# Linear attention's gate and output with tokens on partitions, in a hybrid pooling and attention trunk

**Profiler page.** The page is one execution under the profiler, slowest core; times in us unless marked ns, Lnnn a source line. Parts: engine busy times, 40 slices in busy tenths (PEclk is TensorE's granted clock), DMA queues, the critical chain, the costliest instruction groups (busy, mean ns, idle before and its releaser), DMA issues.

```text
span 1979.6 us, 53345 instructions; the slowest of 8 cores (1972.8 to 1979.6 us)
## 1 busy us (share of the span) xinstructions
PE 1876.3 (95%) x17762; PEld 1527.7 (77%) x17762; DVE 1312.7 (66%) x2263; ACT 1255.1 (63%) x2488; POOL 1004.0 (51%) x1142
## 2 busy tenths in 40 slices
PE   6799999979999999999989999998999999999994
PEld 4688888867777777777778988887777777777773
DVE  4665566787766666666765656657766666666776
ACT  4555455667666666667865455466776766666784
POOL 3448965775333333326573798557333233333454
PEclk8899999999999999999999999999999999999997
DMA  9422222321222213213131223232122122221012
GB/s 189 97 39 44 39 44 34 54 39 23 46 43 42 41 30 51 40 23 47 23 50 27 48 33 55 30 58 44 27 43 45 26 47 42 43 42 28 10 63 118
DMA packets 77848, 92.42 MB, mean 47 GB/s; under 512 B 42256, under 2 KB 44688, under 8 KB 75792
## 3 DMA queue, kind: packets, MB, share of 16 engines
q0 software_dynamic: 36576, 65.75, 21.4%
q1 hardware_dynamic: 41008, 23.25, 4.5%
HBM read 135.83 MB, written 8.39 MB: 73 GB/s over the span
## 4 chain that ended last, share of the span: by engine, by line
PE 84%; ACT 4%; DVE 4%; issue 3%; POOL 3%; DMA 1%; ACTq 0%; DVEq 0%; POOLq 0%
PE ps L352 21%; PE ps L315 20%; PE ps L419 11%; PE ps L332 10%; PE ps L439 10%; PE ps L461 3%; PE ps L368 3%; PE ps L479 3%; PE ps L476 1%; DMA W<-wpack 1%; DVE hnT L868 1%; PE ps L400 1%; PE ps L448 1%; POOL sqA L1095 1%; POOL SB L1157 1%
## 5 line engine op out<-in xcount | busy, mean ns | idle before, releaser
L352 PE MATMUL ps<-Y,W 128*128 128x256 bf16 (+2 forms) x4608 | 480.3, 263 | 22.0 <-POOL Y L1163 8.0
L315 PE MATMUL ps<-hnT,W 128*128 128x256 bf16 (+2 forms) x4608 | 482.3, 263 | 6.1 <-DVE Y L828 4.4
L352 PEld LDWEIGHTS ps<-Y,W 128*128 128x128 bf16 x4608 | 412.1, 99 | 66.6 <-issue 24.2
L315 PEld LDWEIGHTS ps<-hnT,W 128*128 128x128 bf16 x4608 | 414.4, 99 | 60.2 <-issue 10.2
L857 DVE TENSOR_TENSOR h<-h,ps 128x512 f32<-128x512 f32 (+2 forms) x576 | 342.0, 625 | 97.7 <-PE ps L352 91.5
L689 ACT ACTIVATE Sb<-S,el 128x512 bf16<-128x512 f32 x256 | 174.0, 718 | 226.8 <-DVE S L957 221.4
L1163 POOL TENSOR_TENSOR Y<-yt,rs 128x1024 bf16<-128x1024 f32 (+2 forms) x72 | 152.9, 2124 | 286.1 <-ACT rs L712 286.1
L419 PE MATMUL ps<-hnT,W 128*128 128x256 bf16 (+2 forms) x2304 | 252.8, 264 | 0.0
L1179 POOL TENSOR_TENSOR o2s<-o 128x256 f32<-128x256 bf16 (+1 forms) x132 | 86.5, 655 | 318.9 <-ACT o L700 318.5
L419 PEld LDWEIGHTS ps<-hnT,W 128*128 128x128 bf16 x2304 | 209.1, 99 | 44.6 <-issue 1.6
L332 PE MATMUL ps<-hnT,W 128*128 128x256 bf16 (+2 forms) x2304 | 239.4, 262 | 2.9 <-DVE hnT L868 2.3
(11 more groups left out here) (97 smaller groups left out, 2566.7 us busy)
## 6 DMA issues: line engine op xcount, KB each, us to landing
W<-wpack POOLq DMA_DIRECT2D x240, 256.0 KB, 4.9
out<-h SPq DMA_DIRECT2D x7, 1024.0 KB, 3.9
h<-x SPq DMA_DIRECT2D x5, 1024.0 KB, 10.7
kd<-ke SPq DMA_TRANSPOSE x144, 3.4
h<-x POOLq DMA_DIRECT2D x2, 1024.0 KB, 18.9
out<-h SPq DMA_DIRECT2D x2, 512.0 KB, 3.7
h<-x SPq DMA_DIRECT2D x1, 576.0 KB, 6.3
h<-x SPq DMA_DIRECT2D x1, 512.0 KB, 7.2
```

Source lines behind the costliest of these rows:

```text
L315: ins = h.matmul(pz[:, f, :], lhsT=w, rhs=hnT[:, kc, c0:c0 + n], start=kc == 0, stop=kc == 7)
L352: ins = h.matmul(po[:, f, :], lhsT=Wo[:, kc, (2 * gg + f) * 128:(2 * gg + f + 1) * 128], rhs=Y[t % 3][:, kc, lo:n], start=kc == 0, stop=kc ...
```

**Timings so far.**

| what | value |
|---|---|
| time, median of 3 | 1980.38 us (1980.32 to 1980.43) |
| the profiled execution's own time | 1981.44 us |
| its span, slowest core | 1979.6 us (cores 1972.8 to 1979.6) |
| TensorE busy | 1876.3 us (95%) |
| VectorE busy | 1312.7 us (66%) |
| ScalarE busy | 1255.1 us (63%) |
| GpSimd busy | 1004.0 us (51%) |
| chain that ended last | TensorE 84%, ScalarE 4%, VectorE 4%, issue 3%, GpSimd 3%, DMA 1% |

**Reference program.**

```python
def gla_mixer(h, w_in, w_gate2, b_gate, head_norm, w_out):
    proj = h @ w_in
    q, k, v, z, glr = jnp.split(
        proj, [GLA_DK_TOTAL, 2 * GLA_DK_TOTAL, 2 * GLA_DK_TOTAL + D_INNER, 2 * GLA_DK_TOTAL + 2 * D_INNER],
        axis=-1)
    log_a = jax.nn.log_sigmoid((glr @ w_gate2 + b_gate).astype(jnp.float32)) / GATE_TAU  # (B, L, DK_TOTAL)
    ...
    o = o.transpose(1, 0, 3, 2, 4).reshape(B, Lp, GLA_HEADS, GLA_DV)[:, pad:]
    o = o * lax.rsqrt(jnp.mean(o * o, axis=-1, keepdims=True) + EPS)   # per-head RMSNorm
    o = o.reshape(B, L, D_INNER) * head_norm.astype(jnp.float32)
    y = o.astype(h.dtype) * jax.nn.silu(z)
    return y @ w_out
```

**Modification.** For all blocks of a GLA head but the first (144 tokens), z is computed with tokens on partitions, in chunks of 128 tokens and 512 columns, and so is the core output. ScalarE's Square of the output adds up the row by itself (`accum_out`), and two passes over one element per partition give the inverse root. VectorE multiplies z by its sigmoid, GpSimd multiplies that by the head-norm row (loaded once a head, broadcast over partitions) in a later pass, and VectorE multiplies the core output by the inverse root and by this product. A DMA transpose brings the result back to channels on partitions for the output projection. VectorE applies the mask to the scores ahead of the gate. The first block stays as it was, with its `rows`, `row_a`, `row_b` and `scale_y`.

```diff
+def by_token(t):
+
+    return is_gla(t) and T[t][2] > 0
+
+
+def parts(t):
+
+    return 1 if by_token(t) and T[t][2] == NB - 1 else 2
...
+    def normed_late(t):
 
-    def rows_late(t):
-        return T[t][2] == 0
+        return is_gla(t) and not by_token(t)
...
+            if by_token(t):
+                Wz = Wt[s][2][:, :].rearrange("p (kc n) -> p kc n", kc=8)
+                for c, (o, m) in enumerate(CHUNKS[b]):
+                    if g == 0:
+                        h.wait_ge(*hn_done.at((li, b, 7)))
+                    bank(c, (sz_gated, (t, c)))
+                    for kc in range(8):
+                        ins = h.matmul(PS[c][:, :], lhsT=hnT[:, kc, c0 + o:c0 + o + m], rhs=Wz[:, kc, :], start=kc == 0, stop=kc == 7)
+                    ins.then_inc(*z_full.up((t, c)))
+                return
...
+            if by_token(t):
+                h.matmul(PS[5][:, :], lhsT=am[par][:, o:o + m], rhs=vb[gc % 3][:, :], start=True, stop=False)
+                for dc in range(2):
+                    ins = h.matmul(PS[5][:, :], lhsT=qe[par][:, dc, o:o + m], rhs=Sb[(gc + 1) % 2][dc][:, :], start=False, stop=dc == 1)
+                ins.then_inc(*core_full.up((t, c)))
+                return
...
-                if is_gla(t - 1) and not rows_late(t):
+                if normed_late(t - 1):
                     rows(t - 1)
                 att(t)
                 v(t, 0)
-                if is_gla(t - 1) and rows_late(t):
-                    rows(t - 1)
...
+            if by_token(t):
+                if normed_late(t - 1):
+                    h.wait_ge(*y_scaled.at(t - 1))
+                elif parts(t - 1) > c:
+                    h.wait_ge(*y_in[(t - 1) % 2][c].at(t - 1))
+                h.activation(out=yT[c][:, :], in_=PS[5][:, :], func=AF.Square, accum_out=ssq[:, c:c + 1]).then_inc(*o2_done.up((t, c)))
+                h.wait_ge(*o2_done.at((t, c)))
+                if parts(t - 1) > c and by_token(t - 1):
+                    h.wait_ge(*yt_done.at((t - 1, c)))
+                h.activation(out=rt[:, c:c + 1], in_=ssq[:, c:c + 1], func=AF.Ln, scale=1.0 / 512, bias=epsc[:, 0:1]).then_inc(*rt_step.up((t, c, 0)))
+                h.wait_ge(*rt_step.at((t, c, 0)))
+                h.activation(out=rt[:, c:c + 1], in_=rt[:, c:c + 1], func=AF.Exp, scale=-0.5).then_inc(*rt_step.up((t, c, 1)))
+                return
...
+            if by_token(t):
+                h.wait_ge(*sig_step.at((t, k, 2)))
+                s = sg[k][:, :, :].rearrange("p f m -> p (f m)")
+                h.tensor_tensor(out=s, in0=PS[k][:, :], in1=s, op=ALU.mult).then_inc(*sz_gated.up((t, k)))
+                return
...
+            if by_token(t):
+                h.wait_ge(*rt_step.at((t, c, 1)))
+                h.wait_ge(*sg_scaled.at((t, c)))
+                h.scalar_tensor_tensor(out=yT[c][:, :], in0=PS[5][:, :], scalar=rt[:, c:c + 1], in1=zt[c][:, :],
+                                       op0=ALU.mult, op1=ALU.mult).then_inc(*yt_done.up((t, c)))
+                return
...
+                mask(t)
                 gate_sz(t, 0)
-                mask(t)
...
+        def scale_sg(t, k):
+            if not by_token(t) or k >= parts(t):
+                return
+            s = sg[k][:, :, :].rearrange("p f m -> p (f m)")
+            h.wait_ge(*sz_gated.at((t, k)))
+            if T[t][2] == 1 and k == 0:
+                h.wait_ge(*hrow_in.at(t - 1))
+            if by_token(t - 1) and k < parts(t - 1):
+                h.wait_ge(*yt_done.at((t - 1, k)))
+            h.tensor_tensor(out=zt[k][:, :], in0=s, in1=hrow[:, :], op=ALU.mult).then_inc(*sg_scaled.up((t, k)))
...
-            if is_gla(t - 1):
+            if normed_late(t - 1):
                 scale_y(t - 1)
             load_weights(t)
+            if is_gla(t):
+                if T[t][2] == 0:
+                    if is_gla(t - 1):
+                        h.wait_ge(*sg_scaled.at((t - 1, 0)))
+                    h.dma_start(out=hrow[:], in_=hrowp[4 * (T[t][0] // 2) + T[t][1]]).then_inc(*hrow_in.up(t, 16))
+                for k in range(2):
+                    scale_sg(t, k)
...
+            if by_token(t):
+                h.wait_ge(*out_full.at((t - 3, 3)))
+                for c, (o, m) in enumerate(CHUNKS[T[t][2]]):
+                    h.wait_ge(*yt_done.at((t, c)))
+                    h.dma_start_transpose(out=Y[t % 3][:, :, o:o + m], in_=yT[c][:, :]).then_inc(*y_in[t % 2][c].up(t, 16))
```

More of the change, by code:

```diff
@@ L150, in program @@
     cst = dt("cst", [128, 512])
+    hrowp = dt("hrowp", [8, 128, 512])
     out = nc.dram_tensor("out", [128, 8 * SEQ], F32, kind="ExternalOutput").ap()
@@ L177, in program @@
     Y = [sb("Y%d" % i, [128, 4, 256], BF16) for i in range(3)]
+    hrow = sb("hrow", [128, 512], F32)
     arena = sb("arena", [128, ARENA // 4], F32)
@@ L194, in program @@
     SB = over("SB", 28032, F32, [128, 4, 272])
[L195 to L200, removed]
+    yt = over("yt", 23680, F32, [128, 4, 144])
+    yT = [over("yT%d" % i, 23680 + 1024 * i, BF16, [128, 512]) for i in range(2)]
+    o2 = over("o2", 25984, BF16, [128, 4, 128])
+    o2s = over("o2s", 27008, F32, [128, 2, 128])
+    rs = over("rs", 28032, F32, [128, 144])
+    os_ = over("os", 28608, BF16, [128, 144])
+    am = [over("am%d" % i, 28896 + 512 * i, BF16, [128, 256]) for i in range(2)]
+    zt = [over("zt%d" % i, 29920 + 1024 * i, BF16, [128, 512]) for i in range(2)]
+    ssq = over("ssq", 31968, F32, [128, 2])
+    rt = over("rt", 32000, F32, [128, 2])
     PS = [E(nc.psum_tensor("ps%d" % i, [128, 512], F32)) for i in range(8)]
@@ L226, in program @@
     kd_in = [[[signal("kd_in%d%d%d" % (p, dc, i)) for i in range(2)] for dc in range(2)] for p in range(2)]
+    y_in = [[signal("y_in%d%d" % (p, c)) for c in range(2)] for p in range(2)]
+    hrow_in, sg_scaled, rt_step = [signal(k) for k in ("hrow_in", "sg_scaled", "rt_step")]
     sums_end, sql_end = signal("sums_end"), signal("sql_end")
@@ L267, in kd_waits, with gate_used, outputs_in @@
         return kd_in[t % 2][dc][c if b == 0 else 0].at(t)
+    def gate_used(t, k):
+        if is_pool(t):
+            return y_gated.at((t, k))
+        u = t if k < parts(t) else t - 1
+        return sg_scaled.at((u, k)) if by_token(u) else sz_gated.at((u, 2 * k + 1))
+    def outputs_in(t):
+        return [y_in[t % 2][c].at(t) for c in range(len(CHUNKS[T[t][2]]))]
     GW = {"q": 0, "k": 1}
@@ L344, in outp @@
                     h.wait_ge(*w_in[s][2 if li % 2 == 0 else 3][q].at((ui, "o")))
-            h.wait_ge(*(f_step.at((t, "y")) if li % 2 == 0 else y_scaled.at(t)))
+            if by_token(t):
+                for landed in outputs_in(t):
+                    h.wait_ge(*landed)
+            else:
+                h.wait_ge(*(f_step.at((t, "y")) if li % 2 == 0 else y_scaled.at(t)))
             for gg in range(4):
@@ L574, in sig_a @@
         def sig_a(t, k):
-            n = BLOCKS[T[t][2]][1]
+            if k >= parts(t):
+                return
+            n = 256 if by_token(t) else BLOCKS[T[t][2]][1]
             h.wait_ge(*z_full.at((t, k)))
             if t > 0:
-                h.wait_ge(*(y_gated.at((t - 1, k)) if is_pool(t - 1) else sz_gated.at((t - 1, 2 * k + 1))))
+                h.wait_ge(*gate_used(t - 1, k))
             h.activation(out=sg[k][:, :, 0:n], in_=iview(k, n), func=AF.Exp, scale=-1.0).then_inc(*sig_step.up((t, k, 0)))
         def sig_b(t, k):
-            s = sg[k][:, :, 0:BLOCKS[T[t][2]][1]]
+            if k >= parts(t):
+                return
+            s = sg[k][:, :, 0:256 if by_token(t) else BLOCKS[T[t][2]][1]]
             h.wait_ge(*sig_step.at((t, k, 0)))
@@ L695, in square_out @@
             m = CHUNKS[T[t][2]][c][1]
+            h.wait_ge(*core_full.at((t, c)))
+            if by_token(t):
[11 more added lines that the diff above has]
+                return
             po = PS[5][:, 0:4 * m].rearrange("p (f m) -> p f m", f=4)
-            h.wait_ge(*core_full.at((t, c)))
             if o2_prev(t, c):
@@ L704, in row_a @@
             h.wait_ge(*row_full.at(t))
-            if is_gla(t - 1):
-                h.wait_ge(*y_scaled.at(t - 1))
             h.activation(out=rs[:, lo:n], in_=PS[5][:, lo:n], func=AF.Ln, scale=1.0 / 512, bias=epsc[:, 0:1]).then_inc(*rs_step.up((t, 0)))
@@ L749, in scalar @@
                 high((0, OPEN + 1))
-            if t == NT:
-                row_a(t - 1)
-                row_b(t - 1)
             if nb:
@@ L967, in gate_out @@
             if is_gla(t - 1):
-                h.wait_ge(*y_scaled.at(t - 1))
+                for landed in outputs_in(t - 1):
+                    h.wait_ge(*landed)
             h.tensor_tensor(out=yt[:, :, o:o + m], in0=po, in1=Y[t % 3][:, :, o:o + m], op=ALU.mult).then_inc(*yt_done.up((t, c)))
@@ L1069, in o2_prev @@
     def o2_prev(t, c):
[L1070 to L1076, removed]
+        return (t, 0) if c and 0 in [i[0] for i in todo(t)] else None
     def last_chain(t):
@@ L1180, in row_sums @@
             h.wait_ge(*os_step.at((t, c, 0)))
```

(8 more changed lines are left out.)

**Outcome.** New time over old: 1.0284, so slower.

| what | before | after |
|---|---|---|
| time, median | 1980.41 us | 2036.69 us (2036.57 to 2037.13, 4 runs) |
| ratio | | 1.0284, 95% interval 1.0266 to 1.0302 |
| span of the profiled execution, slowest core | 1979.6 us | 2035.2 us |
| TensorE busy | 1876.3 us | 1868.2 us |
| ScalarE busy | 1255.1 us | 1289.4 us |

A forecast was written before the change was run, and what follows sets the result against it. TensorE bounds the kernel before; the changed loop would be bound by ScalarE, 0.0 to 0.4 us longer: about 0.15 us over 56 tiles, or 8 us, plus 1 to 2 us for transposes. Predicted 1988 us, range 1964 to 2008.

The forecast's parts named there:

- the direction: Whole kernel: slower, by a loop bound by ScalarE 0.0 to 0.4 us longer; chances 0.53 slower, 0.14 same, 0.33 faster.
- the transposes: Output transposes at layer ends: 1 to 2 us more in all.
- TensorE's gain: TensorE per tile: gate 3.49 to 3.45 us, row-sum matmul of 0.11 us gone; about 0.15 us, some 8 us over 56 tiles.
- The price of the small passes: ScalarE per chunk: accumulating Square and two dependent one-element passes cost 0.6 to 0.8 us with hand-overs.
- What the loop gave back: ScalarE's loop: the two removed normalizer passes return about 0.7 us, the first 0.47 us.
- slack: Loop between value eviction's end (769.36) and state matmul's start (769.86): 0.5 us free.
- the loop takes the cost twice: Loop through ScalarE and VectorE: both chunks' small passes count, 1.2 to 1.6 us.
- The strongest way to the other side: Small passes hide in slack, TensorE stays the bound, its short-tile waits go: about 1966 us; chance of faster 0.33.

**Why the direction was right and the size wrong.**

The main cause: the head norm's inverse root became three short, dependent ScalarE operations behind each chunk's Square (the read of the accumulator 0.19 us, Ln 0.29 us, Exp 0.20 us), and they stand in a loop that every 256-token tile has to go round: Square, output gate and residual adds on VectorE, state update, state copy, the second chunk's Square, the next tile's gate and sigmoid passes, value eviction, state matmul. One turn took 16.69 us, about TensorE's own time, and takes 17.53 us now. Adding the three operations alone to the kernel before gave 2051.9 us; taking them alone from the changed kernel gave 1964.1 us, with TensorE's wait for the value eviction down from 41.4 to 3.0 us; the change as made measured 2036.7 us.

The prediction said slower, by this loop, but by 0.15 us a tile and 8 us in all, where 0.84 us a steady tile and 56 us were measured. (With the 1 to 2 us that it added for the transposes its terms make 1989 to 1990 us, not the 1988 us that it gave.) The direction was a narrow call: by its own terms the loop would grow by 0.0 to 0.4 us. Point by point:

**TensorE's gain was right and worthless here.** The prediction took about 8 us off TensorE (the gate 3.45 us against 3.49, the row-sum matmul of 0.11 us gone); its busy time fell by 8.1 us, from 1876.3 to 1868.2 us. It shows only where the loop is short: with the three operations left out the tile took 16.49 us, and the time was 13 to 16 us under that of before.

**The price of the small passes was right, at its upper end.** Forecast, from a pass of 64 elements that took 0.22 us, at 0.6 to 0.8 us a chunk, 1.2 to 1.6 us a tile; measured 0.77 us for the first chunk and 0.86 us for the second, 1.63 us a tile. The Exp starts 0.09 us after the Ln's end (791.36 to 791.45). By the Trainium skill's page "ScalarE: Activation LUTs" (section "What ACT_TABLE_LOAD costs") a pass with immediate scale and bias has a fixed part of 186 ns and a `[128,1]` pointer operand adds about 93 ns, which for one element gives an estimate of 0.19 us, and 0.28 us with a pointer. The trace agrees: the Exp took 0.20 us, the Ln, with a pointer for its bias, 0.29 us.

**What the loop gave back was mis-sized: this step failed.** The prediction counted about 0.7 us for the two removed passes over the old norm rows (0.47 and 0.41 us each) and 0.5 us of slack. The loop cut into its stretches, from one state matmul to the next:

| stretch | before us | after us | difference |
|---|---|---|---|
| state matmul to first Square | 3.17 | 3.15 | -0.02 |
| first Square to output gate | 0.83 | 1.60 | +0.77 |
| output gate to second state update | 3.22 | 3.05 | -0.17 |
| state update to second Square | 2.29 | 2.12 | -0.17 |
| second Square to next gate pass | 0.49 | 1.35 | +0.86 |
| gate pass to value eviction | 5.60 | 5.32 | -0.28 |
| value eviction to state matmul | 1.09 | 0.94 | -0.15 |
| sum | 16.69 | 17.53 | +0.84 |

The two removed passes gave back 0.28 us, not 0.7. They had stood between sigmoid passes that each wait for the one before, in gaps most of which stay when they go. The timeline of the kernel before has it already: a sigmoid pass follows the one before it by 0.69 us where nothing stands between (764.64 to 765.33), and by 0.84 us around the first of the two (766.59 to 767.43), so that only 0.15 us of its 0.47 was to be had:

```profile
764.64 0.60 ACT L579 ACTIVATE sg<-ps 128x512 f32<-128x512 f32 x1
765.33 0.63 ACT L584 ACTIVATE sg<-sg 128x512 f32<-128x512 f32 x1
...
766.59 0.58 ACT L579 ACTIVATE sg<-ps 128x512 f32<-128x512 f32 x1
...
767.43 0.63 ACT L584 ACTIVATE sg<-sg 128x512 f32<-128x512 f32 x1
```

A run shows the same from the other side: with the second chunk's Ln and Exp moved into such gaps between the next tile's sigmoid passes, and VectorE's gate of that chunk behind the next tile's mask, the stretch from gate pass to value eviction stayed at 5.32 us and the kernel took 2003.8 us, 33 us less. And the slack was 0.15 us, not 0.5: in the kernel before the eviction ended at 769.36 and the matmul started at 769.86 us, but the hand-over itself takes 0.35 us (822.08 to 822.42 us in the changed kernel, where TensorE waits for the eviction), so only the rest was free. The other 0.36 us came back in the stretches between. Together 0.79 us came back where 1.2 us were counted, and 1.63 less 0.79 is the 0.84 us.

**That the loop takes the cost twice was half right.** Both prices stand in the table, but 0.34 us of the first one comes back in the two stretches behind it. With the passes left out for the first chunk alone the tile fell from 17.53 to 17.10 us, 0.43 us and not 0.8: the state update that they delay also waits for TensorE's projection and state product.

**The step from one head to the next had no term in the prediction.** From the value eviction of the last 256-token block to that of the next head's first block the kernel before took 25.38 us (835.61 to 860.99) and the changed one 27.78 us (856.12 to 883.90). There are six such steps, three in each GLA layer, and together they grew by 13.1 us. TensorE waits in each of them for the next tile's gate passes (11.2 us in all), for the adds (5.9 us) and for VectorE's product of z and its sigmoid in the new form (8.2 us). With the three operations left out the first wait falls to 1.4 us, the second is gone and the third stays (8.3 us), and the six steps take 153.4 us, as good as the 153.8 us of the kernel before. Inside the heads, from the second block to the eighth, one head grew from 98.98 to 104.25 us, and all eight together by 42.4 us. The two make 55.5 of the 56 us. Beyond the steady tile the prediction had allowed only 1 to 2 us, for the transposes at layer ends.

**The transposes** were rightly held to be small, though not as small as that: with all 120 of them left out the time was 2028.8 us, 6 to 8 us less, of which 5.4 us is one wait of TensorE at the end of the first GLA layer. The strongest way to the other side, that the small passes hide in the slack and the time comes to about 1966 us, describes the kernel without them: 1964.1 us.

How much of the 33 us that the other order gave back falls on each of the two moves (on ScalarE and on VectorE) was not tried apart.

**What to carry to other kernels.**

When a step becomes several short operations that wait for each other, price it by fixed costs and hand-overs, and look for the loop that it stands in: a tile whose engines look half idle (ScalarE 63% busy) can still be held by one chain around them. Before counting on what a removed pass gives back, see what stands around it in its engine's order: between operations that wait for each other it was nearly free, and its removal returns only part of its time (here 0.28 of 0.88 us), just as a new one put there cost next to nothing. Slack is what is left after the usual hand-over, not the whole distance between two records.

**What the runs showed of the hardware.**

An accumulating Square leaves a record of its own behind it, the read of the accumulator, 0.19 us, and the pass that uses the sum started 0.34 us after that read began (790.73 to 791.07 us), so the sum is not had for the Square's time alone. The matmul that reads ScalarE's value eviction started 0.35 us after the eviction's end (822.08 to 822.42 us). The 128x512 transposes landed 2.9 us after their issue in the median, and with them that queue went from 4.5% to 10.8% of the DMA engines' time without a wait of TensorE for them in a steady tile; the one wait for them, 5.4 us, came at the end of a layer.
